# The first pass over an expert table: the low part of every fourth block made by GpSimd instead of VectorE

## The chip, the cores and the metric

The kernel is written in Bass, with every wait placed by hand, and runs on one core of a Trainium2 chip. The metric is the device time of one execution in microseconds (us); for a kernel the median of several runs is given. Five engines work side by side, each from its own queue in order: TensorE (PE, with its weight loads as PEld), VectorE (DVE), ScalarE (ACT), GpSimd (POOL) and SyncE (SP), which issues most of the transfers (DMAs). An instruction may wait until a semaphore has reached a number, and may raise one when it is done.

## The reference, cut to what matters

One layer of a decoder trunk for 512 prompt and 64 sample tokens (T = 576), width 2048: a mixer of three kinds of heads, then PEER, a layer of 16384 experts of one neuron each. The change lies in PEER, in the products of the tokens with the table of expert inputs `u_tab`:

```python
def one_block(xb):
    q = (xb @ w_q).reshape(PEER_BLOCK, PEER_HEADS, 2, PEER_DQ // 2)
    scores = jnp.einsum('bhsd,hskd->bhsk', q, sub_keys).astype(jnp.float32)
    sv, si = lax.top_k(scores, PEER_TOPK)
    ...
    gate = jax.nn.softmax(top_v, axis=-1)
    u_sel = jnp.take(u_tab, eidx, axis=0)
    act = jax.nn.gelu(jnp.einsum('bhkd,bd->bhk', u_sel, xb))
    v_sel = jnp.take(v_tab, eidx, axis=0)
    return jnp.einsum('bhk,bhkd->bd', gate * act, v_sel)
```

## The kernel before, in words

The kernel does not gather rows of `u_tab`. It multiplies the tokens with the whole table, in two passes: the first for the last 256 tokens (`TD` = 320 to 576), whose value rows are gathered later, the second for the first 320. A float32 product is made of three products of rounded parts: a matrix x is split into a high part, x rounded to fp32r, and a low part, x minus the high part, and TensorE adds hi·hi, lo·hi and hi·lo.

**Blocks.** A block is 1 MB, 128 partitions by 2048 columns. Blocks n = 0 to 15 (`NQ` = 16) are the query weights, n = 16 to 143 (`NB_ROWS` = 144) the first pass over the table, n = 144 to 271 the second. In the first pass four blocks in a row (q = (n - 16) mod 4 = 0 to 3) are the four quarters of the model width for the same 512 experts; their products add up in the same two banks of PSUM. There are three block buffers, and block n uses number n mod 3. In a buffer lie `blk_raw` and `blk_hi`; `blk_lo` is written over `blk_raw`.

**One block of the first pass** goes through four engines:

- SP (L604 to L609) issues the load as soon as block n - 3, which had the same buffer, has been multiplied (`blk_made`).
- ScalarE (`high`, L1119 to L1121) waits for the load and copies `blk_raw` to `blk_hi`, which rounds it.
- VectorE (`low`, L1744 to L1747) waits for that copy and subtracts: `blk_lo = blk_raw - blk_hi`.
- TensorE (`rows_product`, L2389 to L2404) waits for the low part (`blk_lo_made`) and makes 24 products of 128x512 (L2401 to L2403).

After the fourth quarter ScalarE applies the GELU to the two banks (L1159), makes the high part of the next block that is due, and issues two stores of the activations (L1169). The order on ScalarE is written out in `step_block`.

**VectorE's other work in the pass** is the routing: for five groups of 128 tokens (`ROUTED`) it finds the 16 best keys, the 16 best pairs, and the gates (L1787 to L1840). The low parts are put between its steps by hand: `next_low` (L1783) takes the next block and calls `low`, which waits if the copy is not there. One group of tokens takes 24 low parts: ten among the searches of single keys (L1792), eight after the heads' pairs (L1799), one at L1809, four among the selections (L1820), and one at the end (L1829 or L1833). In the selections each low part follows two tensor-tensor operations and a sum over 128x1024 (L1812, L1815, L1819). What is left is made at L1843.

**GpSimd** has no work in the pass. Its queue there holds the gathers that come after it (`act_column`, L800, and `value_rows`, L807), and the first of them waits until all activations of the pass have been stored (L812).

`blk_lo_made` counts the low parts in the order of the blocks, so before the change block n waits for n + 1.

Of the kernel before, what the change touches and what calls it, by code (L numbers as in the profile page):

```python
# [7 lines left out]
ALU = mybir.AluOpType  # L8
ACT = mybir.ActivationFunctionType
AX = mybir.AxisListType  # L10
F32 = mybir.dt.float32
# [65 lines left out]
def build(nc, a, o):  # L77

    ctx = ExitStack()
    with ctx:  # L80
# [3 lines left out]
        def sem(name):  # L84
            return ctx.enter_context(nc.semaphore(name))
# [157 lines left out]
        blk_raw = [at(U0 + 2 * D * s, D) for s in range(3)]  # L243
        blk_lo = [rounded(f"blk_lo{s}", U0 + 2 * D * s, D) for s in range(3)]
        blk_hi = [rounded(f"blk_hi{s}", U0 + 2 * D * s + D, D) for s in range(3)]
# [82 lines left out]
        def seqs(ap):  # L328
# [21 lines left out]
        wsmall_in, small_made, small_out = sem("wsmall_in"), sem("small_made"), sem("small_out")  # L350
        z_made, z_out = sem("z_made"), sem("z_out")
        gla_state_in, gla_stored = sem("gla_state_in"), sem("gla_stored")
        gla_lin, ln_made, gla_dist, gla_exp, gla_kdec = (sem("gla_lin"), sem("ln_made"), sem("gla_dist"),
                                                        sem("gla_exp"), sem("gla_kdec"))
        gla_tr, gla_ktok, gla_kv, gla_sm, gla_att, gla_attw = (sem("gla_tr"), sem("gla_ktok"), sem("gla_kv"),
                                                               sem("gla_sm"), sem("gla_att"), sem("gla_attw"))
        gla_oout, gla_kvs, gla_states = sem("gla_oout"), sem("gla_kvs"), sem("gla_states")
# [30 lines left out]
        blk_in = [sem(f"blk{k}_in") for k in range(3)]  # L388
        blk_hi_made, blk_lo_made, blk_made, blk_out = (sem("blk_hi_made"), sem("blk_lo_made"), sem("blk_made"),
                                                       sem("blk_out"))  # L390
        row_out = sem("row_out")
        a_saved = [sem(f"a{k}_saved") for k in range(3)]
        ev_in = [sem(f"ev{k}_in") for k in range(RAWS)]
        ag_in = [sem(f"ag{k}_in") for k in range(2)]
# [13 lines left out]
        NQ, NB_ROWS, NB_ALL = KC, KC + NK, KC + 2 * NK  # L408
# [6 lines left out]
        def saves(n):  # L415

            rows_saved = (min(n, NB_ROWS) - NQ) // 4 * 2
            return [16 * (1 + len([x for x in range(rows_saved) if x % 3 == k])
                          + len([m for m in range(NB_ROWS, n) if m % 3 == k])) for k in range(3)]

        def row_bank(s, t):

# [238 lines left out]
        def _(pool):  # L661
# [63 lines left out]
            pool.wait_ge(s5_h, 20)  # L725
            pool.dma_start(o["s5_s"], s_hn).then_inc(s5_stored, 16)
            pool.dma_start(o["s5_p"], s_hp).then_inc(s5_stored, 16)
            pool.wait_ge(gla_kdec, 1)
            for p in range(3):
                if p:  # L730
                    pool.wait_ge(gla_stored, 32 * p)
# [72 lines left out]
            def value_rows(s):  # L804
                if row_clear(s):
# [2 lines left out]
                                        in_offset=bass.IndirectOffsetOnAxis(ap=row_ids[s // P][:, s % P:s % P + 1], axis=0)  # L808
                                        ).then_inc(rows_in[row_sem(s)], 16)

            pool.wait_ge(idx_made, 2)
            for k in range(3):  # L812
                pool.wait_ge(a_saved[k], saves(NB_ROWS)[k])
# [12 lines left out]
        def _(act):  # L826
# [79 lines left out]
                act.activation(g_e2, g_e1, ACT.Ln, bias=1.0).then_inc(ln_made, 1)  # L906

            def gla_decays():
                act.wait_ge(gla_dist, 1)
                act.activation(g_e1, g_la, ACT.Exp, scale=1.0 / GTAU).then_inc(gla_exp, 1)  # L910
                act.activation(g_e2, g_la, ACT.Exp, scale=-1.0 / GTAU).then_inc(gla_exp, 1)
                act.activation(g_sc, g_sc, ACT.Exp, scale=1.0 / GTAU).then_inc(gla_exp, 1)
# [286 lines left out]
            with act.Fori(0, GL) as w:  # L1199
                for u in range(16):  # L1200
# [12 lines left out]
                    if u % 4 < 3:  # L1213
                        n = NB_ROWS + u // 4 * 3 + u % 4
# [51 lines left out]
        def _(dve):  # L1266
# [60 lines left out]
            for i in range(8):  # L1327
                ins = modulated_pair(i)
# [53 lines left out]
            n = 1  # L1382
# [22 lines left out]
            for i in range(20):  # L1405
# [26 lines left out]
                ins = tt(t4[3], bu[0], sinn, ALU.mult)  # L1432
# [8 lines left out]
                for j in range(4):  # L1441
# [3 lines left out]
                    for k in range(2):  # L1445
                        n = 72 if sample else TC
                        ins = dve.tensor_tensor_scan(
                            s_g[:, k, j, 0:n], s_rhos if sample else par[3][:, s:s + 1].broadcast_to([P, TC]),
                            s_in[:, k, j, 0:n], 0.0 if sample else s_g0[:, k, s:s + 1], ALU.mult, ALU.add)
# [44 lines left out]
            for p in range(3):  # L1494
                ins = per_chunk(g_la, g_B, 0, ALU.subtract, p)
                if p < 2:
                    step(ins)
            ins.then_inc(gla_dist, 1)
            dve.wait_ge(gla_exp, 3)
            dve.wait_ge(z_out, FIRST[5])  # L1500
            gq, gk = zF[:, Z_GQ:Z_GQ + 3], zF[:, Z_GK:Z_GK + 3]
# [2 lines left out]
            for p in range(3):  # L1504
                ins = per_chunk(g_la, gk, 2, ALU.mult, p)
                if p < 2:
                    step(ins)
            ins.then_inc(gla_kdec, 1)


            for p in range(3):
# [17 lines left out]
                for n in range(NT):  # L1529
# [3 lines left out]
                    for hh in range(2):  # L1533
                        if n < 4:
                            ins = dve.copy_predicated(att_p[:, n % 2, hh], gla_mask[:, :], bank(2 + 4 * (n % 2) + hh, 0, P))
# [208 lines left out]
            def low(n, k):  # L1744

                dve.wait_ge(blk_hi_made, n + 1)
                tt(blk_lo[k][:, :], blk_raw[k], blk_hi[k][:, :].bitcast(F32), ALU.subtract).then_inc(blk_lo_made, 1)  # L1747
# [34 lines left out]

            def next_low():  # L1783
                n = next(lows)
                low(n, n % 3)

            for turn, n in enumerate(ROUTED):  # L1787
                for c in range(2 * PH):
# [52 lines left out]


            for n in lows:  # L1843
                low(n, n % 3)
            dve.wait_ge(sel_out, 3)
            t4_ = [P, 4, P]
            io = iota[:, :].unsqueeze(1).broadcast_to(t4_)
# [127 lines left out]
        def _(pe):  # L1975
# [119 lines left out]
                    ins.then_inc(gla_lin, 1)  # L2095

            def gla_turn():
                pe.wait_ge(gla_kdec, 1)
                for n in range(NT):
                    nr = P if n < 4 else TS  # L2100
                    for p in range(3):
                        ins = pe.transpose(bank(2 + n, P * p, P, nr), g_la[:, p, P * n:P * n + nr], ident[:, :])
                    ins.then_inc(gla_tr, 1)
# [262 lines left out]

            def block_product(n, k, pieces, between=None, passed=0):

                pe.wait_ge(blk_lo_made, n + 1)
                pe.wait_ge(blk_out, n + (1 - passed))  # L2370
                hi = blk_hi[k][:, :].rearrange("p (c n) -> p c n", n=P)
                lo = blk_lo[k][:, :].rearrange("p (c n) -> p c n", n=P)
                for x, cols in enumerate(pieces):
                    out = bank(2 * k + x, 0, cols.stop - cols.start)
                    for c in range(KC):
                        mm(out, hi[:, c], h_part[0][:, c, cols], start=c == 0, stop=False)  # L2376
                        mm(out, hi[:, c], h_part[1][:, c, cols], start=False, stop=False)  # L2377
                        ins = mm(out, lo[:, c], h_part[0][:, c, cols], start=False, stop=c == KC - 1)  # L2378
                        if x == len(pieces) - 1 and c == KC - 1:
                            ins.then_inc(blk_made, 1)  # L2380
                        if between:
                            between(c)
# [6 lines left out]
            def rows_product(n):  # L2389

                s, q = divmod(n - NQ, 4)
                pe.wait_ge(blk_lo_made, n + 1)
                if q == 0 and s >= 2:
                    pe.wait_ge(row_out, s - 1)
                hi, lo = (x[n % 3][:, :].rearrange("p (i c e) -> p c i e", i=4, c=4) for x in (blk_hi, blk_lo))
                for t in range(2):
                    out = bank(row_bank(s, t)).rearrange("p (i e) -> p i e", i=4)
                    tok = slice(TD + P * t, TD + P * t + P)
                    for c in range(4):
                        first, last = q == 0 and c == 0, q == 3 and c == 3  # L2400
                        mm(out, h_part[0][:, 4 * q + c, tok], hi[:, c], start=first, stop=False)  # L2401
                        mm(out, h_part[1][:, 4 * q + c, tok], hi[:, c], start=False, stop=False)  # L2402
                        ins = mm(out, h_part[0][:, 4 * q + c, tok], lo[:, c], start=False, stop=last)  # L2403
                ins.then_inc(blk_made, 1)  # L2404
# [195 lines left out]
```

## Time and profile before

| | |
|---|---|
| time, median of 3 runs | 4320.89 us (4312.21 to 4323.86) |
| profiled execution: its time; its span | 4323.72 us; 4322.0 us |
| TensorE busy | 4182.5 us, 97% of the span |
| VectorE busy | 2829.8 us, 65% |
| ScalarE busy | 1292.2 us, 30% |
| GpSimd busy | 999.3 us, 23% |
| low parts of blocks on VectorE (L1747), 272 | 623.4 us, 2292 ns each |
| high parts of blocks on ScalarE (L1121), 272 | 520.7 us, 1914 ns each |
| chain that ended last, by engine | PE 85%, DMA 7%, DVE 6%, ACT 2% |

All times of the trace are counted from the start of the profiled span. A share of the span is an average over stages with different limits, so the stage of the change has to be read by itself: by the busy times in its stretch, by the chain of waits there, and by the timeline of single blocks. In the timeline a row gives start, duration, engine, line, operation and operands; what stands in brackets is the idle time of the engine just before it and what ended it.

### The profile page before, as it was taken

Reading aid. Unit: us, or ns where it says so; the run is one execution under the profiler, and the core shown is the slowest. Engines: PE = TensorE matmul, PEld = TensorE weight load, DVE = VectorE, ACT = ScalarE, POOL = GpSimd, SP = SyncE. Lnnn points to the kernel's source line nnn. Section 1 sums busy time; section 2 is a strip of 40 time slices with the busy share of each in tenths; the row PEclk is TensorE's granted clock in tenths of the full one; section 3 lists DMA queues with packets and bytes.
Section 4 is the critical chain, followed back from the end, with each engine's and each line's share of the span. In section 5 each row is a group of like instructions: output and inputs, shape, how many; then the busy total and the mean of one; then the engine's idle time right before and its main releaser. Section 6 shows DMA issues by size and latency. Waiting matters only on the chain.

```text
span 4322.0 us, 63153 instructions
## 1 busy us (share of the span) xinstructions
PE 4182.5 (97%) x26464; PEld 3730.9 (86%) x26464; DVE 2829.8 (65%) x3861; ACT 1292.2 (30%) x1409; POOL 999.3 (23%) x635
## 2 busy tenths in 40 slices
PE   6999999999999899999999999999999999999997
PEld 3777777776699897777777999999999999999996
DVE  2599222213532426888887788877787788888885
ACT  2000101202221313334344444443333333333332
POOL 1000000001100100000000322237877355545430
PEclk9999999998799999999999999999999999999999
DMA  9211212129732224666666788889999989999984
GB/s 387 67 62 51 79 60 74 40 101 363 294 125 86 97 69 151 207 207 209 204 206 203 257 316 324 326 310 395 379 392 385 329 325 337 332 333 329 331 311 147
DMA packets 291812, 994.31 MB, mean 230 GB/s; under 512 B 38568, under 2 KB 107880, under 8 KB 229400
## 3 DMA queue, kind: packets, MB, share of 16 engines
q1 hardware_dynamic: 204600, 652.83, 43.2%
q0 software_dynamic: 48320, 279.88, 16.7%
q10 hardware_dynamic: 38688, 58.73, 3.6%
q8 instruction: 146, 2.39, 0.2%
q14 instruction: 58, 0.48, 0.0%
HBM read 917.71 MB, written 73.64 MB: 229 GB/s over the span
## 4 chain that ended last, share of the span: by engine, by line
PE 85%; DMA 7%; DVE 6%; ACT 2%; issue 0%; POOL 0%; SPq 0%; DVEq 0%; ACTq 0%; POOLq 0%
PE PS L2247 13%; PE PS L2376 8%; PE PS L2377 8%; PE PS L2378 8%; PE PS L2499 7%; PE PS L2501 7%; PE PS L2500 7%; DMA arena<-in_peer_ut 5%; PE PS L2250 4%; PE PS L2401 3%; DVE blk_lo L1747 3%; PE PS L2403 3%; PE PS L2402 2%; PE PS L2000 2%; PE PS L2471 2%; PE PS L2357 2%
## 5 line engine op out<-in xcount | busy, mean ns | idle before, releaser
L1747 DVE TENSOR_TENSOR blk_lo<-arena,blk_hi 128x2048 fp32r<-128x2048 f32 x272 | 623.4, 2292 | 255.7 <-ACT blk_hi L1121 253.4
L2376 PE MATMUL PS<-h_hi,blk_hi 128*128 128x320 f32 (+1 forms) x2496 | 773.0, 310 | 2.6 <-DVE blk_lo L1747 1.9
L2377 PE MATMUL PS<-h_lo,blk_hi 128*128 128x320 f32 (+1 forms) x2496 | 765.5, 307 | 0.0
L2378 PE MATMUL PS<-h_hi,blk_lo 128*128 128x320 f32 (+1 forms) x2496 | 765.4, 307 | 0.0
L807 POOL DMA_INDIRECT arena<-in_peer_v,attw x256 | 485.6, 1897 | 790.7 <-DVE arena L1863 715.0
L1121 ACT ACTIVATE blk_hi<-arena 128x2048 fp32r<-128x2048 f32 x272 | 520.7, 1914 | 408.7 <-DMA arena<-in_peer_ut 406.0
L2499 PE MATMUL PS<-co_hi,ev_hi 128*128 128x320 f32 x2048 | 633.7, 309 | 4.2 <-DVE ev_lo L1897 2.7
L2500 PE MATMUL PS<-co_lo,ev_hi 128*128 128x320 f32 x2048 | 633.4, 309 | 0.0
L2501 PE MATMUL PS<-co_hi,ev_lo 128*128 128x320 f32 x2048 | 633.3, 309 | 0.0
L2247 PE MATMUL PS<-arena 128*128 128x288 f32 x2176 | 551.1, 414 | 2.1 <-DVE arena L1306 2.1
L2247 PEld LDWEIGHTS PS<-arena 128*128 128x128 f32 x2176 | 415.8, 193 | 121.1 <-issue 3.3
L2376 PEld LDWEIGHTS PS<-h_hi,blk_hi 128*128 128x128 f32 x2496 | 469.9, 188 | 4.1 <-ACT arena L1132 1.9
L2377 PEld LDWEIGHTS PS<-h_lo,blk_hi 128*128 128x128 f32 x2496 | 469.8, 188 | 0.0
L2378 PEld LDWEIGHTS PS<-h_hi,blk_lo 128*128 128x128 f32 x2496 | 469.3, 188 | 0.0
L1232 ACT ACTIVATE ev_hi<-arena 128x1024 fp32r<-128x1024 f32 x256 | 271.7, 1061 | 572.7 <-DMA arena<-in_peer_v 299.3
L2401 PE MATMUL PS<-blk_hi,h_hi 128*128 128x512 f32 x1024 | 408.0, 398 | 24.1 <-DVE blk_lo L1747 23.8
L800 POOL DMA_INDIRECT attw<-row_activation_scratch,cap x128 | 188.8, 1475 | 1002.2 <-DMA row_activation_scratch<-arena 963.5
L2402 PE MATMUL PS<-blk_hi,h_lo 128*128 128x512 f32 x1024 | 400.0, 391 | 0.0
L2403 PE MATMUL PS<-blk_lo,h_hi 128*128 128x512 f32 x1024 | 399.8, 390 | 0.0
L2499 PEld LDWEIGHTS PS<-co_hi,ev_hi 128*128 128x128 f32 x2048 | 384.9, 188 | 4.7 <-DVE ev_lo L1897 3.0
L2500 PEld LDWEIGHTS PS<-co_lo,ev_hi 128*128 128x128 f32 x2048 | 385.0, 188 | 0.0
L2501 PEld LDWEIGHTS PS<-co_hi,ev_lo 128*128 128x128 f32 x2048 | 384.9, 188 | 0.0
(470 smaller groups left out, 5928.0 us busy)
## 6 DMA issues: line engine op xcount, KB each, us to landing
arena<-in_peer_ut SPq DMA_DIRECT2D x256, 1024.0 KB, 5.9
arena<-in_peer_v SPq DMA_DIRECT2D x256, 512.0 KB, 6.8
arena<-in_w_ada SPq DMA_DIRECT2D x38, 2048.0 KB, 11.1
arena<-in_w_f SPq DMA_DIRECT2D x17, 2048.0 KB, 7.8
activation_scratch<-arena ACTq DMA_DIRECT2D x128, 160.0 KB
gate_scratch<-arena ACTq DMA_DIRECT2D x10, 2048.0 KB, 14.0
arena<-activation_scratch SPq DMA_DIRECT2D x32, 640.0 KB, 8.4
arena<-gate_scratch SPq DMA_DIRECT2D x32, 640.0 KB, 10.8
```

The costliest lines, as they stand in the source:

```text
L1121: act.activation(blk_hi[k][:, :], blk_raw[k], ACT.Copy).then_inc(blk_hi_made, 1)
L1747: tt(blk_lo[k][:, :], blk_raw[k], blk_hi[k][:, :].bitcast(F32), ALU.subtract).then_inc(blk_lo_made, 1)
L2247: ins = mm(bank(job % 2, 0, HALF), w[:, c, P * (j // 2):P * (j // 2) + P], hT[:, c, HALF * (j % 2):HALF * (j % 2) + HALF], start=c == 0, s ...
L2376: mm(out, hi[:, c], h_part[0][:, c, cols], start=c == 0, stop=False)
L2377: mm(out, hi[:, c], h_part[1][:, c, cols], start=False, stop=False)
L2378: ins = mm(out, lo[:, c], h_part[0][:, c, cols], start=False, stop=c == KC - 1)
L2401: mm(out, h_part[0][:, 4 * q + c, tok], hi[:, c], start=first, stop=False)
L2402: mm(out, h_part[1][:, 4 * q + c, tok], hi[:, c], start=False, stop=False)
L2403: ins = mm(out, h_part[0][:, 4 * q + c, tok], lo[:, c], start=False, stop=last)
L2499: mm(out, ev_hi[k % HIS][:, w], co_hi[n % COS][:, :], start=i == 0, stop=False)
L2500: mm(out, ev_hi[k % HIS][:, w], co_lo[n % COS][:, :], start=False, stop=False)
L2501: ins = mm(out, ev_lo[k % RAWS][:, w], co_hi[n % COS][:, :], start=False, stop=i == RND - 1)
```

## The change

GpSimd makes the low parts of the blocks n = 19, 23, ..., 143, the last quarter of each group of four, 32 of the 128 low parts of the first pass (`on_pool`). They stand in GpSimd's queue one after the other, ahead of the gathers, each with a wait for ScalarE's copy. VectorE leaves these blocks out: where `next_low` comes to one, it does nothing. TensorE waits on a counter of its own for them (`pool_lo_made`), and the numbers of `blk_lo_made` are lowered by the low parts that are no longer counted there. Besides, two counters of the GLA heads, `gla_dist` and `gla_kdec`, become one, `gla_decay`: who waited for `gla_dist` at 1 now waits for `gla_decay` at 1, who waited for `gla_kdec` at 1 for `gla_decay` at 2.

```diff
+        def on_pool(n):
+
+            return NQ < n < NB_ROWS and (n - NQ) % 4 == 3
+
+        def pool_lows(n):
+
+            return len([x for x in range(n + 1) if on_pool(x)])
...
-            pool.wait_ge(gla_kdec, 1)
+            pool.wait_ge(gla_decay, 2)
...
+            for n in range(NQ, NB_ROWS):
+                if on_pool(n):
+                    pool.wait_ge(blk_hi_made, n + 1)
+                    pool.tensor_tensor(blk_lo[n % 3][:, :], blk_raw[n % 3], blk_hi[n % 3][:, :].bitcast(F32), ALU.subtract
+                                       ).then_inc(pool_lo_made, 1)
             pool.wait_ge(idx_made, 2)
...
             def next_low():
                 n = next(lows)
-                low(n, n % 3)
+                if not on_pool(n):
+                    low(n, n % 3)
...
             for n in lows:
-                low(n, n % 3)
+                if not on_pool(n):
+                    low(n, n % 3)
...
             def block_product(n, k, pieces, between=None, passed=0):
 
-                pe.wait_ge(blk_lo_made, n + 1)
+                pe.wait_ge(blk_lo_made, n + 1 - (pool_lows(NB_ROWS) if passed else 0))
...
             def rows_product(n):
 
                 s, q = divmod(n - NQ, 4)
-                pe.wait_ge(blk_lo_made, n + 1)
+                if on_pool(n):
+                    pe.wait_ge(pool_lo_made, pool_lows(n))
+                else:
+                    pe.wait_ge(blk_lo_made, n + 1 - pool_lows(n))
```

VectorE, at the start of the pairs of the third group of tokens (`blk_lo_61`, `_59` and `_60` are the three buffers; the first row is block 74, the next low parts are blocks 75 and 76). Before:

```order
L1747 TENSOR_TENSOR blk_lo_61<-arena,blk_hi_64 128x2048 [waits blk_hi_made,dve_step]
L1793 CAST sel<-sel 128x256
L1796 TENSOR_TENSOR arena<-sel 128x256 [waits dve_step]
L1774 MAX gla_reset<-arena 128x8 [waits dve_step]
L1775 MAX_INDEX gla_reset<-gla_reset,arena 128x8 [waits dve_step]
L1776 MATCH_REPLACE arena<-gla_reset,arena 128x256
L1777 MAX gla_reset<-arena 128x8 [waits dve_step]
L1778 MAX_INDEX gla_reset<-gla_reset,arena 128x8 [waits dve_step]
L1747 TENSOR_TENSOR blk_lo_59<-arena,blk_hi_62 128x2048 [waits blk_hi_made,dve_step]
L1796 TENSOR_TENSOR arena<-sel 128x256
```

The same place with the change (its lines lie some 13 further on):

```order
L1760 TENSOR_TENSOR blk_lo_61<-arena,blk_hi_64 128x2048 [waits blk_hi_made,dve_step]
L1807 CAST sel<-sel 128x256
L1810 TENSOR_TENSOR arena<-sel 128x256 [waits dve_step]
L1787 MAX gla_reset<-arena 128x8 [waits dve_step]
L1788 MAX_INDEX gla_reset<-gla_reset,arena 128x8 [waits dve_step]
L1789 MATCH_REPLACE arena<-gla_reset,arena 128x256
L1790 MAX gla_reset<-arena 128x8 [waits dve_step]
L1791 MAX_INDEX gla_reset<-gla_reset,arena 128x8 [waits dve_step]
L1810 TENSOR_TENSOR arena<-sel 128x256 [waits dve_step]
```

The low part of block 75 is gone, and the pairs of the second head follow those of the first without a wait for a copy between them.

GpSimd, at the end of the pass (`attw<-row_activation_scratch` and `arena<-in_peer_v` are the gathers). Before:

```order
L793 IOTA siluc 128x1 [waits norm_made]
L793 IOTA siluc 128x1 [waits pool_step]
L800 DMA attw<-row_activation_scratch,cap 128x1 [waits pool_step,a1_saved,a2_saved,a0_saved,idx_made]
L800 DMA attw<-row_activation_scratch,cap 128x1 x15
L800 DMA attw<-row_activation_scratch,cap 128x1 [waits sel_made]
L807 DMA arena<-in_peer_v,attw 128x2048
```

With the change:

```order
L822 TENSOR_TENSOR blk_lo_59<-arena,blk_hi_62 128x2048 [waits blk_hi_made]
L822 TENSOR_TENSOR blk_lo_60<-arena,blk_hi_63 128x2048 [waits blk_hi_made]
L822 TENSOR_TENSOR blk_lo_61<-arena,blk_hi_64 128x2048 [waits blk_hi_made]
L808 DMA attw<-row_activation_scratch,cap 128x1 [waits a1_saved,a2_saved,a0_saved,idx_made]
L808 DMA attw<-row_activation_scratch,cap 128x1 x15
L808 DMA attw<-row_activation_scratch,cap 128x1 [waits sel_made]
```

The 32 subtractions (the last three are shown) have come in front of the gathers. TensorE, ScalarE and SP have the same instructions in the same order as before.

## Rows read from the trace of the kernel before

**Rows 1.** The page, costliest groups: busy, mean ns, idle before and who ended it.

```profile
L1747 DVE TENSOR_TENSOR blk_lo<-arena,blk_hi 128x2048 fp32r<-128x2048 f32 x272 | 623.4, 2292 | 255.7 <-ACT blk_hi L1121 253.4
...
L800 POOL DMA_INDIRECT attw<-row_activation_scratch,cap x128 | 188.8, 1475 | 1002.2 <-DMA row_activation_scratch<-arena 963.5
```

**Rows 2.** Busy time, first pass: us, PE, PEld, DVE, ACT, POOL, clock, DMA share, GB/s.

```profile
1647.50:2392.30 744.80, 720.68 (x3095) 574.32 (x3095) 602.84 (x1255) 292.24 (x209) 0.00 (x0) 1.00 0.64 203
```

**Rows 3.** The chain of waits from 1980 to 2030 us: start, duration, what.

```profile
1983.16 7.50 DMA arena<-in_peer_ut
...
1990.69 1.93 ACT blk_hi L1121
...
1992.71 2.30 DVE blk_lo L1747
...
1995.06 0.50 PE PS L2401
...
2006.26 7.22 DMA arena<-in_peer_ut
...
2029.12 6.81 DMA arena<-in_peer_ut
```

**Rows 4.** Timeline of VectorE: the low parts of blocks 27 and 143.

```profile
1717.30 2.29 DVE L1747 TENSOR_TENSOR blk_lo<-arena,blk_hi 128x2048 fp32r<-128x2048 f32 x1 [0.97 <-ACT blk_hi L1121]
...
2384.35 2.29 DVE L1747 TENSOR_TENSOR blk_lo<-arena,blk_hi 128x2048 fp32r<-128x2048 f32 x1 [4.31 <-ACT blk_hi L1121]
```

**Rows 5.** Timeline in a routing stretch: copy of block 39, low parts of 38 and 39.

```profile
1782.80 1.92 ACT L1121 ACTIVATE blk_hi<-arena 128x2048 fp32r<-128x2048 f32 x1 [3.92 <-DMA arena<-in_peer_ut]
...
1780.81 2.29 DVE L1747 TENSOR_TENSOR blk_lo<-arena,blk_hi 128x2048 fp32r<-128x2048 f32 x1
...
1786.79 2.29 DVE L1747 TENSOR_TENSOR blk_lo<-arena,blk_hi 128x2048 fp32r<-128x2048 f32 x1
```

**Rows 6.** Timeline at the start of the pass: block 19's low part and first product.

```profile
1668.02 2.29 DVE L1747 TENSOR_TENSOR blk_lo<-arena,blk_hi 128x2048 fp32r<-128x2048 f32 x1
...
1673.94 0.39 PE L2401 MATMUL PS<-blk_hi,h_hi 128*128 128x512 f32 x1
```

**Rows 7.** GpSimd's groups by line and shape: busy us, mean ns, idle before.

```profile
L773 POOL TENSOR_TENSOR arena<-arena,segm 64x1024 f32<-64x1024 f32 x6 | 11.3, 1886 | 0.0
...
L672 POOL TENSOR_TENSOR gate_tmp<-ident 128x64 f32<-128x64 f32 x1 | 0.3, 317 | 0.1
...
L716 POOL TENSOR_TENSOR arena<-ident 128x32 f32<-128x32 f32 x1 | 0.2, 250 | 0.1
```

**Rows 8.** Timeline of GpSimd and VectorE where both work, before the pass.

```profile
1413.99 2.60 POOL L787 TENSOR_TENSOR h2T<-h2T,scaleg 128x256 f32<-128x256 f32 x1 [222.70 <-DVE h2T L1736]
...
1413.83 2.29 DVE L1747 TENSOR_TENSOR blk_lo<-arena,blk_hi 128x2048 fp32r<-128x2048 f32 x1
```

**Rows 9.** Timeline of TensorE in other stages: a matmul at full speed, three after waits.

```profile
3376.05 0.31 PE L2501 MATMUL PS<-co_hi,ev_lo 128*128 128x320 f32 x1
3379.10 0.63 PE L2499 MATMUL PS<-co_hi,ev_hi 128*128 128x320 f32 x1 [2.75 <-DVE ev_lo L1897]
...
88.22 0.65 PE L2000 MATMUL PS<-arena,silu 128*32 128x256 f32 x4 [1.84 <-DMA arena<-in_w_ada]
...
4277.90 0.30 PE L2512 MATMUL PS<-ident,arena 128*128 128x128 f32 x1 [3.13 <-DVE arena L1918]
```

**Rows 10.** Busy time and granted clock (0.50 or 1.00) right after those three waits.

```profile
3378.70:3382.00 3.30, 2.90 (x11) 2.90 (x12) 3.30 (x5) 3.11 (x6) 0.00 (x0) 0.50 0.94 299
...
88.30:91.50 3.20, 3.20 (x32) 1.31 (x32) 0.16 (x1) 0.00 (x0) 0.00 (x0) 0.50 1.03 428
...
4277.90:4281.00 3.10, 2.81 (x24) 2.57 (x24) 1.89 (x6) 0.00 (x0) 0.00 (x0) 1.00 0.00 0
```

**Rows 11.** Timeline of SP and ScalarE: block 63's load issued, its copy.

```profile
1914.85 0.37 SPq L607 DMA_DIRECT2D arena<-in_peer_ut  x1
...
1920.18 1.92 ACT L1121 ACTIVATE blk_hi<-arena 128x2048 fp32r<-128x2048 f32 x1 [3.49 <-DMA arena<-in_peer_ut]
```

More of the change, by code:

```diff
@@ L352, in build @@
         gla_state_in, gla_stored = sem("gla_state_in"), sem("gla_stored")
-        gla_lin, ln_made, gla_dist, gla_exp, gla_kdec = (sem("gla_lin"), sem("ln_made"), sem("gla_dist"),
-                                                        sem("gla_exp"), sem("gla_kdec"))
+        gla_lin, ln_made, gla_decay, gla_exp = (sem("gla_lin"), sem("ln_made"), sem("gla_decay"),
+                                                        sem("gla_exp"))
         gla_tr, gla_ktok, gla_kv, gla_sm, gla_att, gla_attw = (sem("gla_tr"), sem("gla_ktok"), sem("gla_kv"),
@@ L390, in build @@
                                                        sem("blk_out"))
-        row_out = sem("row_out")
+        row_out, pool_lo_made = sem("row_out"), sem("pool_lo_made")
         a_saved = [sem(f"a{k}_saved") for k in range(3)]
@@ L908, in gla_decays @@
             def gla_decays():
-                act.wait_ge(gla_dist, 1)
+                act.wait_ge(gla_decay, 1)
                 act.activation(g_e1, g_la, ACT.Exp, scale=1.0 / GTAU).then_inc(gla_exp, 1)
@@ L1497, in _ @@
                     step(ins)
-            ins.then_inc(gla_dist, 1)
+            ins.then_inc(gla_decay, 1)
             dve.wait_ge(gla_exp, 3)
@@ L1507, in _ @@
                     step(ins)
-            ins.then_inc(gla_kdec, 1)
+            ins.then_inc(gla_decay, 1)
             for p in range(3):
@@ L2097, in gla_turn @@
             def gla_turn():
-                pe.wait_ge(gla_kdec, 1)
+                pe.wait_ge(gla_decay, 2)
                 for n in range(NT):
```

## The prediction

> **What bounds the kernel now.** I read the page first, then the busy time of the first pass, then the chain of waits inside it, then the timeline of single blocks. On the page the subtraction that makes a low part is the group with most idle time behind another engine [rows 1]: VectorE waits for ScalarE's copies, so VectorE as a whole is not what limits. The first pass over the table runs from 1647.5 to 2392.3 us; in these 744.8 us TensorE is busy 720.7, VectorE 602.8, GpSimd 0.00 [rows 2]. The limit is a loop of waits, which the chain shows for one group of four blocks [rows 3]: the load of block 75 (7.50 us), ScalarE's high part (1.93), VectorE's low part (2.30), then 11.25 us of TensorE (blocks 75 and 76), and at 2006.26 the next load of the same kind, block 79, which had to wait until block 76 was read out of its buffer. One turn is 23.10 us, the next 22.86. The reader should see that the low part in this loop is that of the last block of a group of four (n-16 = 3 modulo 4): exactly the one that the change moves. The other three blocks of a group hang on the same turn with time to spare.
>
> How tightly it hangs: for 24 of the 32 such blocks VectorE starts at most 0.10 us after ScalarE's copy has ended, and TensorE's first product follows 0.05 us after the low part; the first of them is block 27, the last block 143 [rows 4], and block 75 shows it whole: 1992.71 + 2.30 = 1995.01, product at 1995.06 [rows 3]. Of the other eight, blocks 19 and 23 at the start have slack: the low part of 19 starts at 1668.02, is done at 1670.31, and its product starts at 1673.94, 3.63 us later [rows 6]. Five (39, 63, 87, 111, 135) lie in a stretch of routing where VectorE itself sets the pace, a low part every 5.98 us, and comes late: the copy of block 39 is done at 1784.72, its low part starts at 1786.79, 2.07 us later [rows 5]. The eighth, block 91, has part of such a slack.
>
> **The change, part by part.**
>
> *The low part on GpSimd.* The trace has no 128x2048 subtraction on GpSimd. Its nearest rows are tensor-tensor operations with two dense inputs of 32 columns (250 ns) and 64 columns (317 ns) [rows 7]: 67 ns for 32 columns, 2.09 ns a column. Extended by 1984 columns: 317 + 4154 = 4.47 us. The other end is the row with a broadcast input, 1024 columns in 1886 ns: twice that, 3.77 us at most, or 3.57 if the part that does not grow is taken off. I take 4.40, close to the dense rows, because here both inputs are dense; the ends are 3.57 and, if it is held up a little, 5.0. Against VectorE's 2.29 [rows 1] that is 2.11 us more, and since it lies in the loop, nothing covers it. 24 blocks x 2.11 = **+50.6 us**. Block 91, with half of it covered, gives +1. At the start, 2.11 fits into the slack of 3.63 [rows 6].
>
> The Trainium skill, "GPSIMD Engine Reference", section on performance versus the Vector engine, gives 4497 ns for a tensor-tensor of 2048 fp32 columns on GpSimd and 2293 ns on VectorE, and advises VectorE for such work. VectorE's figure agrees with the 2292 ns of this trace [rows 1]; GpSimd's no row here shows. With 4.50 in place of 4.40 the term would be 53.0 us.
>
> *VectorE's queue.* It loses 32 subtractions, 73 us of work. That is worth nothing in the 24 groups: VectorE stood waiting there. It is worth something in the five routing stretches, where the pace of 5.98 us stands against products of 5.6 (half of 11.25): some 0.4 us at each of four blocks, 8 us in all. The slower low part at the fourth block takes it back: 2.11 us more against the 2.07 by which VectorE is late, and nothing left of the wait that the earlier blocks no longer have. I put these stretches at 0, with -8 and +5 as ends.
>
> *GpSimd and VectorE at the same time.* When GpSimd started an operation at 1413.99 while VectorE's subtraction of two SBUF inputs ran (1413.83 to 1416.12), it took 2.60 us [rows 8]. So a running subtraction of VectorE holds GpSimd up. In the loop this should meet nobody: when the copy of such a block ends, VectorE is in the routing's searches, and its next subtraction is the low part of the following block. That one may have to wait for GpSimd's end and then takes 2.29 us; the products of the block that GpSimd has just made ready take 5.6, so 3.3 us are left. Price 0; rival 3 has the other case.
>
> The Trainium skill, "SBUF — State Buffer", section on who interferes with whom, says that GpSimd and a VectorE instruction with two SBUF inputs exclude each other for the whole instruction. The collision above agrees. By that rule taken alone VectorE would stand still for 4.4 us in each group; it has that time outside the routing stretches.
>
> *TensorE's clock.* This follows from the first term. TensorE's wait before these products is 0.3 to 1.0 us now (11.90 us from load to product at block 75 less two products of 5.5; with the shorter load at 2029.12, 0.7 less [rows 3]); with 2.11 more it becomes 2.4 to 3.1. Such waits occur elsewhere in this trace. After one of 2.75 us, ended at 3379.10, the granted clock is 0.50 (1.2 in place of 2.4 GHz) from 3378.7 to 3382.0, and a matmul takes 0.63 in place of 0.31 us; after one of 1.84 us at 88.22 it is also 0.50; after one of 3.13 us at 4277.90 it stays 1.00 [rows 9, 10]. In the first pass it now averages 1.00 [rows 2]. A stretch at 0.50 of about 3.4 us (the 3.3 of the row and its ends) does 1.7 us less work, and products of these blocks lie in the loop. I take three waits in four, between the two in three of these rows and all: 24 x 0.75 x 1.7 = **+30.6 us**. The ends are 0 and 24 x 1.7 = 41.
>
> *Hidden.* The 32 operations stand in GpSimd's queue ahead of the gathers, which wait for the stores of the last group anyway (963.5 us of idle time, [rows 1]); if the last low part were late, the gathers would be late with it, but the product that it feeds comes before those stores. SP and ScalarE issue the same instructions in the same order. TensorE waits on another counter, same place. The two GLA counters joined into one keep their waits. All 0.
>
> **Sum.** 50.6 + 1 + 30.6 = +82 us. The profiled execution took 4323.7 (span 4322.0), so it would take 4406; the median of the three runs is 4320.9, 2.8 below it, so I forecast **4403 us**.
>
> **The rivals.**
> 1. *The clock stays up.* For it: the wait of 3.13 us that cost nothing, and the dense work around these waits. Against: the two others. It gives 4320.9 + 52 = 4373.
> 2. *GpSimd is as fast as in its broadcast row*, 3.57 us. Then 24 x 1.28 = 31, and waits of 1.6 to 2.3 us of which half would cost clock: 24 x 0.5 x 1.7 = 20. 4372. Against it: both inputs are dense here.
> 3. *The two engines block each other*, so that a low part takes 5.5 us from copy to product, as the collision's 2.60 us shows is possible: 24 x 3.2 = 77, and every wait (over 3.5 us) costs clock, at times twice: 24 x 2 = 48. 4446. Against: VectorE mostly runs searches when GpSimd starts, not subtractions.
> 4. *The loads land sooner, and it is not slower.* In the routing stretches, at 5.98 us a block, these loads follow the one before by 6 us, not by 5.5, and block 63's landed after 5.3 us (issued 1914.85, copy at 1920.18 [rows 11]), not 7.2 as in the loop. If a shifted order gave that to the 24 groups, it would pay back 1.9 of 2.11 us, waits would stay under 1 us, and no clock would be lost: 24 x 0.2 = 5, 4326. It decides from a load of about 5.3 us on. Against: load and predecessor both hang on the products of the loop, which move together, so their distance stays at 5.5.
> 5. *VectorE's queue is the bound and gets its 73 us back.* All idle time of TensorE in the pass is 744.8 - 720.7 = 24.1 us [rows 2]; more cannot be won: 4297. Against: [rows 4]. That the change doesn't do what it says needs GpSimd held by an earlier instruction; its queue is empty there.
>
> **How the numbers follow.** Forecast 0.62, rival 1 0.16, rival 2 0.08, rival 3 0.09, rival 4 0.03, rival 5 0.02. The range reaches from 4362, under rivals 1 and 2, to 4432, which takes in 5.0 us on GpSimd with every wait costing clock (65 + 41 = 106, 4427); rival 3 and the last two lie outside. A measurement of this kernel tells 0.3%, 13 us, from no change. Faster by more: rival 5, 0.02. Within: rival 4, 0.03. Slower: 0.95.
>
> **What would show it.** GpSimd: 32 subtractions of 4.3 to 4.5 us, VectorE's count at 240. The turn of the chain goes from 23 to 25 or 26.5 us, with GpSimd's operation in it. TensorE's waits for GpSimd: 2.4 to 3.1 us, 24 or more times. The granted clock of the pass falls from 1.00 to about 0.96 (18 stretches of 3.4 us in 827); if it stays 1.00, rival 1. VectorE's waits grow. Wrong would be operations over 5 us, loads of 5 us in the loop, or waits on VectorE's low parts where there are none now.

## The result, and the profile after

The changed kernel takes 4410.64 us (median of 4 runs, 4407.03 to 4419.99) against 4316.55 for the kernel before on the same chip (4 runs, 4311.64 to 4323.86): a ratio of 1.0217, 95% interval 1.0204 to 1.0229, 94 us more. The forecast was 4403 in a range of 4362 to 4432.

First the page of the changed kernel: the two groups that make low parts (busy us, mean ns | idle before, and who ended it). They answer to [rows 1].

```profile
L1760 DVE TENSOR_TENSOR blk_lo<-arena,blk_hi 128x2048 fp32r<-128x2048 f32 x240 | 571.1, 2380 | 383.1 <-ACT blk_hi L1134 381.9
...
L822 POOL TENSOR_TENSOR blk_lo<-arena,blk_hi 128x2048 fp32r<-128x2048 f32 x32 | 146.0, 4563 | 897.0 <-ACT blk_hi L1134 897.0
```

The change does what it says: 32 subtractions on GpSimd, 4.56 us each, 240 left on VectorE. VectorE spends 52 us less on its low parts (623.4 to 571.1) and waits 128 us longer for ScalarE's copies (253.4 to 381.9): what it no longer does, it waits.

Who waits for GpSimd stands in TensorE's list of waits (us in total, times, longest), of the kernel before and after in turn:

```profile
PE PS L2401 <- DVE blk_lo L1747: 23.8, 42, 6.6
```

```profile
PE PS L2419 <- POOL blk_lo L822: 78.3, 30, 3.2
...
PE PS L2419 <- DVE blk_lo L1760: 10.5, 9, 6.6
```

Thirty of the 32 blocks make TensorE wait, all but blocks 19 and 23. (The profile counts such a wait from the modelled end of the matmul before. Where this text gives waits of single blocks and their sums, they are counted from 0.23 us after that matmul's start, its distance to the next at full clock, which makes each about 0.16 us longer.) The busy time of the first pass answers to [rows 2] (columns as there; the clock is the third from the end):

```profile
1648.80:2488.60 839.80, 750.96 (x3093) 597.75 (x3093) 573.35 (x1226) 291.72 (x209) 146.03 (x32) 0.96 0.57 180
```

The pass grew from 744.80 to 839.80 us, by 95.0: the whole loss lies in it. TensorE's busy time rose by 30.3 us with the same matmuls, because its mean granted clock fell from 1.00 to 0.96; the other 64.7 are time in which it stood. One turn of the loop, the chain of waits from 2020 to 2082 us, against [rows 3] (start, duration, what):

```profile
2023.73 7.75 DMA arena<-in_peer_ut
2031.51 1.93 ACT blk_hi L1134
2033.50 4.55 POOL blk_lo L822
2038.10 0.53 PE PS L2419
2038.63 0.43 PE PS L2420
...
2041.62 0.40 PE PS L2421
2042.01 0.23 PE PS L2419
...
2050.90 7.29 DMA arena<-in_peer_ut
```

It is the same chain with GpSimd's 4.55 us where VectorE's 2.30 stood. The turn is 2050.90 - 2023.73 = 27.17 us in place of 23.10. The matmuls from 2038.63 on follow each other every 0.43 us, from 2042.01 on every 0.23: after the wait the clock is at its lower level, and the window of these 3.4 us shows it as 0.50, that is 1.2 in place of 2.4 GHz:

```profile
2038.40:2041.80 3.40, 3.40 (x9) 2.62 (x8) 3.33 (x7) 0.00 (x0) 0.00 (x0) 0.50 0.28 107
```

There are 20 such stretches in the pass behind waits of GpSimd's blocks; the products of one of these blocks then take 7.2 us from first to last and not 5.6.

### The profile page after: what moved, and what is told of

The parts are those of the page before. It is cut to its first block, busy times and chain, and to the rows that moved or that the text cites. A ratio compares the mean times of both kernels' runs of the same rounds, so it can differ in the third digit from the quotient of the medians.

```text
span 4418.2 us, 63128 instructions
## 1 busy us (share of the span) xinstructions
PE 4216.9 (95%) x26464; PEld 3758.1 (85%) x26464; DVE 2797.0 (63%) x3829; ACT 1292.6 (29%) x1409; POOL 1131.7 (26%) x667
## 4 chain that ended last, share of the span: by engine, by line
PE 85%; DMA 7%; POOL 3%; ACT 2%; DVE 2%; issue 1%; SPq 0%; DVEq 0%; ACTq 0%; POOLq 0%
PE PS L2262 12%; PE PS L2391 8%; PE PS L2392 8%; PE PS L2393 8%; PE PS L2517 7%; PE PS L2519 7%; PE PS L2518 7%; DMA arena<-in_peer_ut 5%; PE PS L2265 4%; PE PS L2419 3%; POOL blk_lo L822 3%; PE PS L2420 3%; PE PS L2421 3%; PE PS L2015 2%; PE PS L2489 2%; PE PS L2372 2%
## 5 line engine op out<-in xcount | busy, mean ns | idle before, releaser
L1760 DVE TENSOR_TENSOR blk_lo<-arena,blk_hi 128x2048 fp32r<-128x2048 f32 x240 | 571.1, 2380 | 383.1 <-ACT blk_hi L1134 381.9
L2419 PE MATMUL PS<-blk_hi,h_hi 128*128 128x512 f32 x1024 | 421.0, 411 | 88.8 <-POOL blk_lo L822 78.3
L2420 PE MATMUL PS<-blk_hi,h_lo 128*128 128x512 f32 x1024 | 413.0, 403 | 0.0
L2421 PE MATMUL PS<-blk_lo,h_hi 128*128 128x512 f32 x1024 | 411.6, 402 | 0.0
L822 POOL TENSOR_TENSOR blk_lo<-arena,blk_hi 128x2048 fp32r<-128x2048 f32 x32 | 146.0, 4563 | 897.0 <-ACT blk_hi L1134 897.0
```

## The experiments

Each run was timed beside the kernel before on its own chip, where that took 4323.9 to 4325.7 us; differences are ratio less one, times that. The four questions: is it the place in the loop or GpSimd itself, is the clock a term of its own, do the two engines block each other, and where are the 12 us that the forecast missed.

**Another block of the group on GpSimd.**

```diff
-            return NQ < n < NB_ROWS and (n - NQ) % 4 == 3
+            return NQ < n < NB_ROWS and (n - NQ) % 4 == 0
```

> GpSimd makes the low part of the first block of each group of four (20, 24, ... 140: 31 blocks) in place of the last; the last is VectorE's again. Theory (the 4.55 us count only where the low part lies in the loop of waits): these blocks have about 1.2 to 2.7 us between the low part they could have had and their product, so the 2.25 us more cost 0 to 0.6 us a block, +0 to +20 us on the time before, 4317 to 4337, GpSimd's operations again 4.5 to 4.6 us. Rival A (GpSimd working beside VectorE costs by itself, whichever block it takes): about the same as the change, +75 to +95, 4392 to 4412.

Measured: 4327.24 us, ratio 1.0008 (0.9998 to 1.0018), +3 us. GpSimd's 31 subtractions are as slow as in the change:

```profile
L822 POOL TENSOR_TENSOR blk_lo<-arena,blk_hi 128x2048 fp32r<-128x2048 f32 x31 | 142.5, 4598 | 798.6 <-ACT blk_hi L1134 798.6
```

TensorE does wait for them (25.8 us in 27 waits), but mostly in place of the waits that came at the other blocks before, and the granted clock falls behind one of them (block 132). In the trace the pass takes 753.0 us in place of 744.8, so the price lies somewhere from 3 to 8 us. So GpSimd beside VectorE costs little by itself; nearly the same slow work, 146 and 142 us of it, cost 94 us on one block of a group and under a tenth of that on its neighbour.

**The same delay without GpSimd.** ScalarE copies the high part twice for the blocks that the change moves; the second copy is the one that is signalled.

```diff
-                    high(n + 1, (n + 1) % 3, 16 * ((n + 1) // 3 + 1))
+                    twice = NQ <= n < NB_ROWS - 1 and (n - NQ) % 4 == 2
+                    (high_twice if twice else high)(n + 1, (n + 1) % 3, 16 * ((n + 1) // 3 + 1))
```

> GpSimd makes nothing; VectorE makes all low parts; ScalarE makes the high part of the last block of each group twice (the second copy waits for the first and is the one that is signalled), some 2.0 to 2.1 us later. Theory (any delay in that place goes into the loop, and TensorE's clock falls with the longer waits): 24 blocks x 2.05 = +49, the clock +15 to +30; the five blocks in routing stretches and blocks 19 and 23 are covered by VectorE's lateness or slack; +60 to +80, 4377 to 4397. Rival A (it is GpSimd beside VectorE that costs): under +10, below 4327.

Measured: 4400.67 us, ratio 1.0170 (1.0146 to 1.0194), +74 us, from a delay of 1.95 us (ScalarE's timeline: the two copies of a block begin at 1996.54 and 1998.49). The granted clock falls behind 15 of these blocks:

```profile
1648.90:2472.20 823.30, 743.31 (x3093) 591.58 (x3093) 603.79 (x1257) 350.38 (x241) 0.00 (x0) 0.96 0.57 183
```

No GpSimd, and the same kind of loss, 74 us for 1.95 us of delay where the change has 94 for 2.26: the delay in that place is enough, whoever makes it.

**TensorE kept at work while it waits.** The change, and ten matmuls into a bank that nobody reads ahead of each wait for GpSimd.

```diff
                 if on_pool(n):
+                    for x in range(10):
+                        mm(bank(0), h_part[0][:, x, 0:P], h_part[0][:, x, 0:512], start=True, stop=True)
                     pe.wait_ge(pool_lo_made, pool_lows(n))
```

> The change, and before TensorE's wait for each of GpSimd's low parts ten matmuls of 512 columns into a bank that nobody reads, about 2.3 us. Theory (waits and clock are two terms): the granted clock of the pass stays at 1.00 and products of the last blocks take 5.6 us again, so 31 us come back; blocks 19, 23 and 91, which wait little, pay 2.3 us each: the time is +66 to +72 on the time before, 4383 to 4389 against 4411 for the change. Rival B (the half clock does not come from these waits): no gain, 4411 to 4418. Rival C (filler itself holds up the product): over 4418.

Measured: 4392.80 us, ratio 1.0161 (1.0144 to 1.0178), +70 us, where the change has +94. The pass's clock (here up to 2454.0 us) is at 1.00 again, and the real product follows GpSimd at full speed (TensorE's timeline):

```profile
1637.40:2454.00 816.60, 791.80 (x3414) 635.04 (x3413) 578.97 (x1225) 292.36 (x209) 147.66 (x32) 1.00 0.58 185
```

```profile
2016.74 2.43 PE L2409 MATMUL PS<-h_hi 128*128 128x512 f32 x10
2019.56 0.50 PE L2421 MATMUL PS<-blk_hi,h_hi 128*128 128x512 f32 x1 [0.39 <-POOL blk_lo L822]
2019.89 0.39 PE L2422 MATMUL PS<-blk_hi,h_lo 128*128 128x512 f32 x1
```

Work for nothing made the kernel 24 us faster than the change. Waits and clock are two terms: about 65 us of the one, about 30 of the other. In the traces filler gives back the second whole (the products of the 128 blocks take 31.6 us less than in the change); TensorE's waits with the filler in them are 8.4 us longer, 7.4 of that at blocks 19, 23 and 91, where there was little or nothing to wait for.

**Half the columns on each engine.**

```diff
-                if not on_pool(n):
-                    low(n, n % 3)
+                low(n, n % 3, 1024 if on_pool(n) else D)
```

and GpSimd's subtraction runs on columns 1024 to 2047; the product waits for both.

> The low part of the last block of each group is split: columns 0 to 1023 by VectorE, 1024 to 2047 by GpSimd, at the same time. If the two engines do not hinder each other: GpSimd 2.3 us, VectorE 1.2, the low part ready as early as before, 4312 to 4325. If each excludes the other for a whole instruction: 1.2 + 2.3 = 3.5 us, 1.2 more in 29 blocks = +35, and a few half-clock stretches, 4350 to 4365. From the overlaps in the trace of the change (VectorE's 2.29 became 2.6 to 3.7 us beside some 2.5 us of GpSimd) I expect something between, GpSimd's half 2.4 to 2.9 us: 4320 to 4340.

Measured: 4361.84 us, ratio 1.0082 (1.0059 to 1.0106), +36 us. Block 75 in VectorE's and GpSimd's timelines:

```profile
2007.53 3.44 DVE L1761 TENSOR_TENSOR blk_lo<-arena,blk_hi 128x1024 fp32r<-128x1024 f32 x1 [0.66 <-ACT blk_hi L1135]
2007.51 2.38 POOL L822 TENSOR_TENSOR blk_lo<-arena,blk_hi 128x1024 fp32r<-128x1024 f32 x1 [21.39 <-ACT blk_hi L1135]
```

GpSimd begins 0.02 us earlier and takes its 2.38 us; VectorE's half, 1.23 us where it runs by itself, ends 1.08 us after GpSimd's. They run one after the other. Expected was something between sharing and exclusion; it is exclusion, and splitting this subtraction between the two engines is worse than VectorE's 2.29 us alone. The Trainium skill, "SBUF — State Buffer", section "SBUF: two separate sides", says that the one that starts first holds the shared port pair for its whole instruction; this run agrees, with the numbers above.

**Only the counters.** The change with no block on GpSimd.

```diff
-            return NQ < n < NB_ROWS and (n - NQ) % 4 == 3
+            return False
```

> The change with no block given to GpSimd: only the joined GLA counters and the new count remain. Theory and rivals alike: no difference, 0 +- 5 us. If the counters cost something by themselves, it would show here.

Measured: 4323.26 us, ratio 0.9997 (0.9987 to 1.0007). The joined counters cost nothing.

**Only the five blocks in the routing stretches**, and **all but these five**.

```diff
-            return NQ < n < NB_ROWS and (n - NQ) % 4 == 3
+            return n in (39, 63, 87, 111, 135)
```

> GpSimd makes the low part of blocks 39, 63, 87, 111 and 135 alone, those in the five routing stretches. As the prediction had it (VectorE's 2.07 us of lateness and GpSimd's 2.11 us more cancel): 0, from -8 to +5 us. Theory after the trace of the change (GpSimd starts with the copy's end, its whole 4.55 us lie in the loop, and waits of 2 to 2.8 us cost the clock in some): 5 x 2.2 = +11, with the clock +11 to +18 us.

Measured: 4324.11 us, ratio 1.0003 (0.9994 to 1.0013), +1 us. My theory of that moment fell, and the prediction's 0 held for these five alone. Block 63 shows it: with GpSimd (this run), the low part is ready at 1921.60 + 4.61 = 1926.21, and with VectorE (the run of the counters, whose times up to here differ from this one's by 0.1 us) at 1924.07 + 2.29 = 1926.36.

```profile
1921.60 4.61 POOL L822 TENSOR_TENSOR blk_lo<-arena,blk_hi 128x2048 fp32r<-128x2048 f32 x1 [133.99 <-ACT blk_hi L1134]
```

```profile
1924.07 2.29 DVE L1760 TENSOR_TENSOR blk_lo<-arena,blk_hi 128x2048 fp32r<-128x2048 f32 x1
```

The other way round, the change without them, and the change itself beside it:

```diff
-            return NQ < n < NB_ROWS and (n - NQ) % 4 == 3
+            return NQ < n < NB_ROWS and (n - NQ) % 4 == 3 and n not in (39, 63, 87, 111, 135)
```

> The change, but blocks 39, 63, 87, 111 and 135 (the five in the routing stretches) stay with VectorE: 27 on GpSimd. If these five cost nothing, as the prediction had it and as they did alone: the same time as the change, within 4 us. Theory (in a stretch the longer of two loops counts, VectorE's pace of 4 x 5.98 = 23.9 us a group or the loop with GpSimd's low part, 25 to 27 us; alone the first is the longer, in the change the second): 5 x (25 to 27 less 23.9) = 5 to 15 us less than the change, likeliest 11.

> The change itself once more, beside the run without the five: 1.0204 to 1.0229 of the kernel before, as measured.

Measured: 4407.12 us, ratio 1.0196 (1.0182 to 1.0210), without the five, and 4420.76, ratio 1.0227 (1.0213 to 1.0241), for the change: 13.6 us between them (the ends of the two intervals leave 1 to 26). The same five blocks cost 1 us where the other 27 are VectorE's, and about 14 where the other 27 are GpSimd's. The next part says how.

**The products in another order**, on the kernel before and on the change. TensorE waits for the high part, makes the 16 products of a block that need no low part, and only then waits for the low part. Shown on the kernel before:

```diff
-                pe.wait_ge(blk_lo_made, n + 1)
+                pe.wait_ge(blk_hi_made, n + 1)
...
+                for t in range(2):
+                    for c in range(4):
+                        out, h_hi, h_lo = operands(t, c)
+                        mm(out, h_hi, hi[:, c], start=q == 0 and c == 0, stop=False)
+                        mm(out, h_lo, hi[:, c], start=False, stop=False)
+                pe.wait_ge(blk_lo_made, n + 1)
                 for t in range(2):
...
-                    for c in range(4):
-                        first, last = q == 0 and c == 0, q == 3 and c == 3
-                        mm(out, h_part[0][:, 4 * q + c, tok], hi[:, c], start=first, stop=False)
-                        mm(out, h_part[1][:, 4 * q + c, tok], hi[:, c], start=False, stop=False)
-                        ins = mm(out, h_part[0][:, 4 * q + c, tok], lo[:, c], start=False, stop=last)
+                    for c in range(4):
+                        out, h_hi, h_lo = operands(t, c)
+                        ins = mm(out, h_hi, lo[:, c], start=False, stop=q == 3 and c == 3)
```

> The kernel before with the products of the first pass in another order: TensorE waits for the high part only, makes the 16 products of a block that need the high part alone (3.6 us), and waits for the low part before the 8 that need it. Theory (copy, low part and product follow one another in the loop; what is hidden behind 3.6 us of products costs nothing): VectorE's 2.29 us leaves the loop, of the 35 us that TensorE waits in the pass all but the 8 us at its start and the high parts that come late go, -20 to -27 us on the time before. Rival A: the order of the products changes nothing because the loads set the pace, -5 to 0.

> The change with the same order of products. Theory: GpSimd's 4.55 us are hidden as well, 3.6 us by the block's own 16 products and the rest by the time that TensorE is behind the high part; waits over 1 us and half-clock stretches go, and the time is that of the split before, or up to 8 us more: -27 to -12 us on the time before, over 105 us less than the change. Rival A (GpSimd beside VectorE costs by itself): over +30 on the time before.

Measured: 4280.29 us, ratio 0.9897 (0.9881 to 0.9912), -45 us, on the kernel before; 4284.69, ratio 0.9903 (0.9887 to 0.9919), -42 us, on the change. Both beat both kernels; that GpSimd has a quarter of the low parts makes no difference between them that the intervals can tell. The pass of the first, then of the second:

```profile
1646.20:2351.30 705.10, 702.20 (x3096) 580.66 (x3095) 602.31 (x1255) 292.12 (x209) 0.00 (x0) 1.00 0.67 214
```

```profile
1647.50:2354.20 706.70, 703.55 (x3095) 579.86 (x3093) 580.72 (x1221) 291.96 (x209) 148.05 (x32) 1.00 0.66 214
```

TensorE is busy 702.20 of 705.10 us, and a block follows the one before every 5.44 us. In the second, block 75's low part is 4.62 us long as ever, and is covered (GpSimd's, then TensorE's timeline):

```profile
1974.72 4.62 POOL L822 TENSOR_TENSOR blk_lo<-arena,blk_hi 128x2048 fp32r<-128x2048 f32 x1 [17.31 <-ACT blk_hi L1134]
```

```profile
1976.10 0.39 PE L2419 MATMUL PS<-blk_hi,h_hi 128*128 128x512 f32 x1
...
1979.72 1.98 PE L2428 MATMUL PS<-blk_lo,h_hi 128*128 128x512 f32 x8
```

It is ready at 1979.34; the first 16 products run from 1976.10, and the first that needs it comes at 1979.72. The gain is larger than the 20 to 27 us that I expected. By the traces 39.7 of the 45 us that the kernel before gains lie in the pass (744.80 to 705.10). I had left the 7.9 us wait at the start of the pass (block 17) and those for late copies as they were. Of the first, 2.9 us are left, now between block 17's first 16 products and its last 8, and the clock still falls behind it; the others go. Of 35.6 us of waits before the blocks' products 1.9 are left, and the products take 6 us less, even with those 2.9 us among them: a block's products that come straight after others take 0.13 us less than those after a wait.

## Why the prediction was right, and where it was off

**The loop, 24 blocks: right.** In the two traces the waits before these 24 blocks' products sum to 14.5 and 69.7 us, +55.2, where the step had 24 x 2.11 = 50.6; the difference is mostly GpSimd's duration, 4.55 us and not 4.40 (24 x 0.15 = 3.6). I had chosen near the dense rows [rows 7]; with their full extension, 4.47, it would have been 52.3. The figure of the Trainium skill, "GPSIMD Engine Reference", section on performance versus the Vector engine, 4497 ns, is 1% below what was measured, a median of 4552 ns. The runs with another block on GpSimd and with the doubled copy show that place and delay are the cause.

**The clock: right, with two sizes that cancel.** The step had 18 stretches of 1.7 us, 30.6 us. On the 24 blocks that it counted it was 16 stretches, and their products took 25.6 us more, 1.6 each: two in three and not three in four. Four more are in the routing stretches, so that the pass has 20 of them and 32.0 us, close to the forecast 30.6 by luck. How long TensorE stood does not decide it alone: of the waits of 2.0 to 3.4 us, one of 2.05 (block 111) was followed by the lower level, one of 3.00 (block 47) was not. The filler run shows that this term is caused by the waits.

**The five routing stretches: wrong, 0 in place of about 13 us.** The step that failed is "The slower low part at the fourth block takes it back: 2.11 us more against the 2.07 by which VectorE is late". It is true of these blocks alone, as the run with only them shows. But it took the lateness of the kernel before as it was, with an ordinary group ahead of the stretch. In the change the waits ahead of it give VectorE time, and when the stretch begins it is not late: of the waits of about 0.4 us before each of a stretch's four blocks only that of the third is left as it was. The run without these five shows it: there VectorE makes their low parts itself, and starts them 0.10 to 0.82 us after the copy has ended, where it was 1.56 to 2.85 us in the kernel before. Block 63 as an example: first its low part in the kernel before, 2.55 us after its copy was done (at 1922.10 [rows 11]), then its copy and its low part in that run, 0.79 us apart:

```profile
1924.66 2.29 DVE L1747 TENSOR_TENSOR blk_lo<-arena,blk_hi 128x2048 fp32r<-128x2048 f32 x1
```

```profile
1944.69 1.92 ACT L1134 ACTIVATE blk_hi<-arena 128x2048 fp32r<-128x2048 f32 x1 [4.37 <-DMA arena<-in_peer_ut]
1947.40 2.29 DVE L1760 TENSOR_TENSOR blk_lo<-arena,blk_hi 128x2048 fp32r<-128x2048 f32 x1
```

Without VectorE's pace the loads of these blocks follow the one before by 5.4 us again and take longer, and nothing covers GpSimd. Why such a load takes longer, no run here shows. Blocks 62 and 63 of the changed kernel (ScalarE, GpSimd, TensorE):

```profile
1946.01 1.92 ACT L1134 ACTIVATE blk_hi<-arena 128x2048 fp32r<-128x2048 f32 x1 [3.08 <-DMA arena<-in_peer_ut]
1952.67 1.92 ACT L1134 ACTIVATE blk_hi<-arena 128x2048 fp32r<-128x2048 f32 x1 [4.74 <-DMA arena<-in_peer_ut]
```

```profile
1954.66 4.56 POOL L822 TENSOR_TENSOR blk_lo<-arena,blk_hi 128x2048 fp32r<-128x2048 f32 x1 [22.01 <-ACT blk_hi L1134]
```

```profile
1959.28 0.50 PE L2419 MATMUL PS<-blk_hi,h_hi 128*128 128x512 f32 x1 [2.20 <-POOL blk_lo L822]
```

The load of block 63 was issued at 1945.47, and its copy starts 7.2 us later; before it was 5.3 [rows 11]. (The 2.20 us in brackets are the 2.36 of this text's count.) Over the five, the waits at their own blocks rise by 10.2 us, those at the first two blocks of their groups fall by 3.4, and four half-clock stretches add 6.4: +13.2. Left out of the change they gave back 13.6. That is the 12 us between forecast (+82) and result (+94): the two large terms were off by +4.6 and -5.0 us, which cancel, and that is luck too. The median itself, 4411, lies nearer to the forecast 4403 than +94 to +82, because the kernel before took 4316.55 us this time and not 4320.89.

**Block 91 and the start: right.** Block 91 got a wait of 1.40 us (1 forecast; 2.91 in the trace of the change's second timing), blocks 19 and 23 none.

**VectorE's freed 73 us: right.** It waits 128 us more. 21 us of the 73 it did not even get, because its subtractions next to GpSimd's take longer:

**The collision: right, priced 0.** Where VectorE's next low part begins before GpSimd's is done, it ends about one subtraction after it (VectorE's and GpSimd's timelines, blocks 32 and 31):

```profile
1749.39 2.86 DVE L1760 TENSOR_TENSOR blk_lo<-arena,blk_hi 128x2048 fp32r<-128x2048 f32 x1 [2.59 <-ACT blk_hi L1134]
```

```profile
1745.56 4.55 POOL L822 TENSOR_TENSOR blk_lo<-arena,blk_hi 128x2048 fp32r<-128x2048 f32 x1 [22.06 <-ACT blk_hi L1134]
```

GpSimd ends at 1750.11, VectorE 2.14 us later at 1752.25, and block 32's product comes at 1755.74: 3.5 us to spare (3.3 forecast).

**The rivals.** The clock did not stay up (1); GpSimd was not near its broadcast row (2); the engines do exclude each other, but not in this place (3); the loads in the loop still take 6.8 to 8.1 us from issue to landing (4); VectorE's queue was not the bound (5).

## What to carry to other kernels

Ask of an operation that is moved to a slower engine where it lies in the loop that sets the pace, not how idle the other engine is: the same subtraction cost 0.1 to 0.3 us at one block of a group and 3 us at its neighbour. And a wait is not only its own length: on TensorE it cost half as much again in clock here (25.6 us on 55.2). What two loops share can't be priced stretch by stretch with the lateness seen before; ask which of them is longer after the change. Before an operation is moved, look whether its consumer really needs it first: ordering the products so that the low part is wanted last was worth 45 us here, and left no difference between the two engines that the intervals can tell.

## What the runs showed of the hardware

- Two subtractions of SBUF inputs on VectorE and GpSimd, started 0.02 us apart, run one after the other: 2.38 us, and 1.08 us more for a half that takes 1.23 us by itself.
- Ten needless matmuls ahead of a wait kept TensorE's granted clock at 1.00 in a pass that had 0.96 without them, and saved 24 us.
- The length of a wait alone does not fix whether the clock falls: 20 of the 30 waits for GpSimd were followed by some 3.4 us at half clock, one of 2.05 us among them, and one of 3.00 us was not.
- The load of block 63 took 5.3 us from issue to copy where it followed the one before by 6.0 us, and 7.2 where it followed by 5.4. The distance is not all of it: the load of a group's first block took 5.1 us at 5.7 (median of the kernel before), and the cause stays open.
